# A hybrid decoder layer on one core: the samples' input projection computed inside the prompt's, and the samples' phase without its loop

## The chip, the core and the metric

The kernel runs on one core of one Trainium2 chip. The engines are TensorE (PE in the profile, its weight loads PEld), VectorE (DVE), ScalarE (ACT), GpSimd (POOL) and SyncE (SP), which issues most of the DMAs. Each runs its own list of instructions in order and meets the others at semaphores; the lists and the waits are written out by hand in this kernel. The metric is device time in microseconds, the median of several runs.

## What is computed

One decoder layer for a prompt of 2048 tokens and for 8 samples of 4 new tokens each (32 rows), with the same weights. D is 1024.

```
h = rmsnorm(x, g_norm)
proj = h @ w_in                       # 1024 x 10240
u_p, z_p, q, k, v, z_r, gates = split(proj)      # 1024, 1024, 1024, 1024, 2048, 2048, 2048
pooled = multi_scale_pool(u_p, pool_buf, ...)    # trailing means of 2, 4, 8, 16 rows, minus the row; grouped 256x256
y_pool = (pooled * silu(z_p)) @ w_branch_pool
o, s_new = retention(rope(q), rope(k) / 16, v, ret_state)      # 4 heads, 256 x 512 state each
y_ret = (groupnorm(o) * gn_ret * silu(z_r)) @ w_branch_ret
merged = sigmoid(gate_p) * y_pool + sigmoid(gate_r) * y_ret
y = rmsnorm(x + merged @ w_out, g_final)
```

The outputs are y for prompt and samples, the last 15 pool rows and the retention states of both. A sample starts from its own pool rows and states; the prompt from zeros.

## The kernel before

**First phase: the prompt's projection.** The 40 slices of 256 columns of w_in are *jobs* (`job_list`), done once for tokens 0 to 1023 (jobs 0 to 39, `j < NJ`) and once more for tokens 1024 to 2047 (jobs 40 to 79). Each job is a 2 x 2 block product done as seven block products (A11B11, A12B21, S2T2, S1T1, S3T3, S4B22, A22T4, in this order on TensorE). Operands are split in a high and a low part in fp32r; a product is 4 row blocks of three matmuls (`split_product`, lines 1064 to 1066: high by high, high by low, low by high), with a 128 x 128 piece of weights stationary and 512 tokens moving. ScalarE (`weight_high`, line 1482) and VectorE (`weight_low`) split the weights up to six products ahead, POOL forms the sums of weight blocks; ScalarE and VectorE `evict` the products from banks 0 to 5 into part_s, part_v and c_out. `product` counts finished products; the evictions of step i wait for product i.

k and v jobs also have to be transposed, which happens in the job after: `turn(j - 1, q)`, q = 0 to 3, follows the products 1 to 4 on TensorE, four transposes into bank 6 or 7 (`6 + q % 2`, line 1112); ScalarE (`turn_high`, line 1532) and VectorE (`turn_low`, line 1908) take them out in their steps i = q + 2, behind that step's eviction and weight split, into one of TURNED buffers; SP stores that. TensorE waits for `turn_lo` of the group before last (line 1108). `turn_lo` counts the groups taken out. In the last jobs of the first half the tokens of the second half are normalised and transposed through banks 6 and 7 as well, staged in HBM (x_d), and read back in job 39 (`x_load`, `x_new_high`, `x_new_low`).

**Second phase: the prompt's rest**, four blocks of 512 tokens: retention, pooling, the branches, w_out and the final norm. The change doesn't touch it.

**Third phase: the samples** (from line 859 on SP, 1311 on TensorE, 1706 on ScalarE, 2191 on VectorE, 1000 on POOL). After the prompt's last results are stored, x_sample and constants are loaded, x is normalised and transposed into sx with four copies of the 32 columns. A hardware loop runs over the four heads: panels of eight fp32 matmuls with sx stationary and 512 weight columns moving give q and k together (SQK), v (SV) and z_r (SZ); then rotation, scores, and a loop over the 8 samples in which the state is loaded, multiplied (line 1387), updated (line 1380, VectorE adds it to s_in), scaled on ScalarE and stored by POOL; then the group norm, the gate, and w_branch_ret (SBR). After the loop come panels for u, z_p and the gates (8 panels, line 1349), the pool windows on VectorE, the grouped mix, w_branch_pool and w_out. Weights go through a ring of 8 slots of 256 rows x 512 columns (s_w). An fp32 matmul appears as two records in the trace.

## Time and profile before

| | |
|---|---|
| time, median of 3 runs | 3215.37 us (3214.0 to 3220.16) |
| profiled execution | 3216.77 us, of which the span of instructions is 3215.2 us |
| mean granted TensorE clock | 0.975 of 2.4 GHz |
| TensorE busy | 3014.9 us, 94% of the span |
| VectorE, ScalarE, POOL busy | 57%, 36%, 22% |
| DMA | 582 MB, mean 181 GB/s |

A row of a timeline names start and length in us, engine, line, operation, out<-in and count, and in brackets the idle time before it with what ended it. A matmul's length is its latency; matmuls follow each other faster than that, so their pace is read from their starts. A window's row gives busy time of each engine with the number of instructions, the granted clock (PEclk), and the share and rate of DMA.

### The profile page before, as it was taken

To read this page: it belongs to the slowest core of one execution; us is meant where nothing else is said; L and a number is where in the kernel's file an instruction comes from. 1 tells how busy PE (TensorE), PEld (TensorE's weight loads), DVE (VectorE), ACT (ScalarE), POOL (GpSimd) and SP (SyncE) were. 2 spreads that over 40 slices of the span, in tenths; PEclk is the share of its full clock that TensorE was granted. 3 is DMA by queue.
4 is the path that set the end of the run, shared out by engine and by line. 5 is a ranking of instruction groups with operands and counts; after the bars stand their busy time and mean duration, and the time that the engine had idled before them with its cause. 6 is when DMAs were issued, how large, how long until landed. Compare 5 with 4: busy or idle time off the path is not lost.

```text
span 3215.2 us, 36287 instructions
## 1 busy us (share of the span) xinstructions
PE 3014.9 (94%) x13000; PEld 2314.8 (72%) x13000; DVE 1830.2 (57%) x2594; ACT 1152.7 (36%) x1892; POOL 713.1 (22%) x499
## 2 busy tenths in 40 slices
PE   6999999998899999999997999999999999969997
PEld 6888888876678888888876877777787777742222
DVE  7666667663354657676664665565666566623331
ACT  4444443434454444444432333332333333312210
POOL 3343434342232343434340000000000000001110
PEclk8999999999999999999998999999999999989999
DMA  4535353534544444444438445535645553557885
GB/s 128 206 119 198 126 189 132 183 111 158 158 155 131 170 157 164 151 170 145 171 107 301 178 174 209 223 138 217 232 158 195 212 223 117 180 186 283 283 310 193
DMA packets 297599, 582.06 MB, mean 181 GB/s; under 512 B 24840, under 2 KB 167688, under 8 KB 286255
## 3 DMA queue, kind: packets, MB, share of 16 engines
q1 hardware_dynamic: 292039, 562.73, 49.6%
q0 software_dynamic: 5392, 17.12, 1.4%
q8 instruction: 102, 1.67, 0.2%
q14 instruction: 66, 0.54, 0.1%
HBM read 410.63 MB, written 169.50 MB: 180 GB/s over the span
## 4 chain that ended last, share of the span: by engine, by line
PE 76%; DVE 8%; issue 8%; DMA 4%; ACT 2%; POOL 1%; SPq 1%; DVEq 0%; ACTq 0%; POOLq 0%
PE bank L1064 22%; PE bank L1066 21%; PE bank L1065 21%; PE bank L1349 7%; PE bank L1387 2%; PE bank L1112 1%; DMA raw<-in_w_out 1%; DMA raw<-in_w_branch_pool 1%; DMA xs<-in_x_prompt 1%; DVE z_in L2029 1%; DVE win_a L1768 1%; DVE wa_lo L1768 1%; PE bank L1059 1%; PE bank L1380 1%; DVE win_b L1768 1%
## 5 line engine op out<-in xcount | busy, mean ns | idle before, releaser
L1064 PE MATMUL bank<-xa_hi,wa_hi 128*128 128x512 f32 x2240 | 887.4, 396 | 16.2 <-ACT part_v L1494 7.4
L1066 PE MATMUL bank<-xa_hi,wa_lo 128*128 128x512 f32 x2240 | 877.2, 392 | 0.0
L1065 PE MATMUL bank<-xa_lo,wa_hi 128*128 128x512 f32 x2240 | 876.6, 391 | 0.0
L1064 PEld LDWEIGHTS bank<-xa_hi,wa_hi 128*128 128x128 f32 x2240 | 423.6, 189 | 102.9 <-issue 10.1
L1066 PEld LDWEIGHTS bank<-xa_hi,wa_lo 128*128 128x128 f32 x2240 | 423.2, 189 | 89.6
L1065 PEld LDWEIGHTS bank<-xa_lo,wa_hi 128*128 128x128 f32 x2240 | 423.9, 189 | 85.2
L1768 DVE TENSOR_TENSOR wa_lo<-w_raw,wa_hi 128x512 fp32r<-128x512 f32 x320 | 304.9, 957 | 193.8 <-ACT wa_hi L1482 192.8
L1768 DVE TENSOR_TENSOR wa_lo<-w_sum,wa_hi 128x512 fp32r<-128x512 f32 x240 | 191.6, 798 | 237.5 <-ACT wa_hi L1482 237.2
L1768 DVE TENSOR_TENSOR w_lo<-raw,w_hi 128x512 fp32r<-128x512 f32 (+1 forms) x288 | 180.7, 659 | 245.8 <-ACT w_hi L1588 245.8
L1482 ACT ACTIVATE wa_hi<-w_raw 128x512 fp32r<-128x512 f32 x320 | 201.0, 628 | 250.4 <-PE bank L1066 250.4
L1588 ACT ACTIVATE w_hi<-raw 128x512 fp32r<-128x512 f32 (+1 forms) x288 | 166.7, 603 | 307.6 <-PE bank L1066 142.3
L994 POOL TENSOR_TENSOR inv_std<-var_eps,half 128x2 f32<-128x2 f32 x32 | 25.7, 802 | 997.1 <-DVE var_eps L2014 997.1
L949 POOL TENSOR_TENSOR w_sum<-w_raw,w_sum 128x512 f32<-128x512 f32 x80 | 128.7, 1609 | 399.9 <-DVE wa_lo L1768 398.0
L1064 PE MATMUL bank<-og_hi,w_hi 128*128 128x512 f32 x512 | 204.5, 399 | 8.4 <-DVE z_in L2029 8.4
L1065 PE MATMUL bank<-z_lo,w_hi 128*128 128x512 f32 x512 | 202.9, 396 | 0.0
L1066 PE MATMUL bank<-og_hi,w_lo 128*128 128x512 f32 x512 | 201.6, 394 | 0.0
L1482 ACT ACTIVATE wa_hi<-w_sum 128x512 fp32r<-128x512 f32 x240 | 149.8, 626 | 124.2 <-PE bank L1066 115.2
L955 POOL TENSOR_TENSOR w_sum<-w_raw,w_sum 128x512 f32<-128x512 f32 x80 | 105.8, 1322 | 317.0 <-DVE wa_lo L1768 317.0
L1768 DVE TENSOR_TENSOR c_out<-bank,part_s 128x512 f32<-128x512 f32 x144 | 99.1, 688 | 111.1 <-PE bank L1066 94.8
L961 POOL TENSOR_TENSOR c_out<-c_out,tmp 128x1024 f32<-128x1024 f32 x48 | 118.0, 2458 | 182.2 <-ACT tmp L1526 182.2
L1349 PE MATMUL bank<-s_w,sx 128*32 128x512 f32 (+1 forms) x320 | 142.4, 604 | 2.6 <-DVE s_ext L2212 2.6
L951 POOL TENSOR_TENSOR w_raw<-w_raw 128x512 f32<-128x512 f32 x80 | 139.7, 1747 | 0.0
(238 smaller groups left out, 4625.7 us busy)
## 6 DMA issues: line engine op xcount, KB each, us to landing
w_raw<-in_w_in SPq DMA_DIRECT2D x80, 1024.0 KB, 5.2
v_d<-turned SPq DMA_DIRECT2D x64, 512.0 KB, 3.2
qk_s<-qk_d SPq DMA_DIRECT2D x32, 1024.0 KB, 6.9
v_s<-v_d SPq DMA_DIRECT2D x32, 1024.0 KB, 12.1
raw<-in_w_branch_ret SPq DMA_DIRECT2D x128, 256.0 KB, 3.5
s_w<-in_w_in SPq DMA_DIRECT2D x64, 512.0 KB, 4.9
tabs<-in_c_rope SPq DMA_DIRECT2D x16, 1024.0 KB, 5.5
qk_d<-high SPq DMA_DIRECT2D x32, 512.0 KB, 4.6
```

What stands on the lines that cost most here:

```text
L949: pool.tensor_tensor(w_sum[:, 1], b22, w_sum[:, 0], ALU.subtract).then_inc(w_summed, 1)
L951: pool.tensor_tensor(b12, b22, b12, ALU.subtract).then_inc(w_summed, 1)
L955: pool.tensor_tensor(w_sum[:, 1], b21, w_sum[:, 1], ALU.subtract).then_inc(w_summed, 1)
L961: pool.tensor_tensor(c_out[:, j % 2, t], c_out[:, j % 2, t], tmp[t][:], ALU.mult).then_inc(z_mul, 1)
L1064: pe.matmul(out, lh, rh, start=first, stop=False, skip_group_check=onto)
L1065: pe.matmul(out, lh, rl, start=False, stop=False, skip_group_check=onto)
L1066: return pe.matmul(out, ll, rh, start=False, stop=last, skip_group_check=onto)
L1349: mm = pe.matmul(banks[bank][0:lhs.shape[-1], at_col:at_col + width], lhs, s_w[:, n % SRING, k % 2, 0:width], start=first, stop=last)
L1387: mm = pe.matmul(banks[1][0:S, :], s_qm[:, a, q * S:(q + 1) * S], s_in[:, q, a, :], start=False, stop=q == SB - 1 and a == 1)
L1482: act.activation(wa_hi[:, n % SLOTS], src, ACT.Copy).then_inc(wa_hi_done, 1)
L1588: act.activation(w_hi[:, u % RING, 0:width], raw[:, u % RAW, 0:width], ACT.Copy).then_inc(w_hi_done, 1)
L1768: return dve.tensor_tensor(out, a, b_, op).then_inc(s, 1)
```

## The change

The 32 sample rows are normalised in job 38 and transposed into `sx`, now in fp32r with high and low rows (96 columns). In every job of the second half TensorE multiplies them with the split weights that lie there for the prompt: with B11 and B21 into columns 0 to 127 of bank 6, with B12 - B11 and B22 into columns 128 to 255. ScalarE copies the first product alone, then both sums, into sm_out, and SP stores that in HBM (sp_d, 96 x 384 for a job). Bank 6 is no longer free for turns from job 40 on, so these all go to bank 7. TURNED falls to 2 to make room.

In the samples' phase, now written out for the four heads, the panels on w_in are gone. SP loads the parts of q, k and v (each four times, for the 128 partitions) and of z_r, z_p, u and gates; VectorE and POOL add high to low rows and the first product to the second sum. u, z_p and gates of a head are handled inside the head. Constants of all heads are loaded at once, gn_ret is taken from the prompt's tile, the states of the next head are loaded as soon as this head's are scaled, the weight ring has 6 slots. The core of the diff:

```diff
-TURNED = 3
+TURNED = 2
...
+SROWS = 96
+SCOLS = 3 * P
+SRING = 6
...
+        def turn_bank(j, q):
+            return 6 + q % 2 if j < NJ else 7
...
@@ SP @@
-                    sp.wait_ge(x_turned, PROD * NS * PAIRS)
+                    sp.wait_ge(x_turned, PROD * NS * PAIRS + 1)
+                    sp.wait_ge(sx_ready, 1)
...
+            def store_sample(j):
+                sp.wait_ge(sm_copied, 2 * (j - NJ) + 2)
+                sp.dma_start(sp_d[j - NJ], sm_out[:]).then_inc(sm_stored, 16)
...
             for j in range(ALL):
+                if j > NJ:
+                    store_sample(j - 1)
                 if j + 2 < ALL:
                     weights(j + 2)
...
+            def load_parts(h):
+                if h >= 2:
+                    sp.wait_ge(s_dve.sem, s_dve.done("head", h - 1, None))
+                    sp.wait_ge(s_act.sem, s_act.done("head", h - 1, None))
+                for i, part in enumerate((SQ, SK, SV0, SV1)):
+                    for c in range(COPIES):
+                        sp.dma_start(s_p[h % 2][c * S:(c + 1) * S, i], job(h, part)).then_inc(s_p_in[h % 2], 16)
...
+            def load_states(h):
+                for q in seqs:
+                    if h:
+                        sp.wait_ge(s_act.sem, s_act.done("head", h - 1, f"scaled{q}"))
+                    src = io["state_ret"][0, q, h].rearrange("(k p) v -> p k v", p=P)
+                    sp.dma_start(s_in[:, q], src).then_inc(s_state_in[q], 16)
...
+            load_parts(0)
+            load_states(0)
...
+            load_rest(0)
+            for n in range(4):
+                load_pair(n)
+            for h in range(1, HEADS):
+                load_parts(h)
+                load_states(h)
+                load_rest(h)
+                for n in range(4 * h, 4 * h + 4):
+                    load_pair(n)
@@ POOL, in each head @@
+                pool.wait_ge(s_pt_in, 16 * 6 * (h + 1))
+                pool.tensor_tensor(part[:, :, 0], part[:, :, 0], part[:, :, 1], ALU.add).then_inc(s_pt_sum, 1)
+                pool.wait_ge(s_pt_sum, 2 * h + 1)
+                pool.tensor_tensor(part[:, :, 0, 2 * P:], part[:, :, 0, 2 * P:], part[:, :, 0, 0:P], ALU.add)\
+                    .then_inc(s_pt_sum, 1)
@@ TensorE @@
+                if j >= NJ and i in (A11B11, A12B21, S1T1, S4B22):
+                    mm = sample(j, i, s)
                 mm.then_inc(product, 1)
+
+            def sample(j, i, s):
+                n = j - NJ
+                if i == A11B11:
+                    pe.wait_ge(sx_ready, 1)
+                    if n:
+                        pe.wait_ge(sm_copied, 2 * n)
+                if i == A12B21:
+                    pe.wait_ge(sm_copied, 2 * n + 1)
+                out = banks[6][0:SROWS, 0:P] if i in (A11B11, A12B21) else banks[6][0:SROWS, P:2 * P]
+                for k in range(KH):
+                    x = sx[:, k + (0 if i in (A11B11, S1T1) else KH), :]
+                    pe.matmul(out, x, wa_hi[:, s, k, :], start=i == A11B11 and k == 0, stop=False, skip_group_check=True)
+                    mm = pe.matmul(out, x, wa_lo[:, s, k, :], start=False, stop=k == KH - 1, skip_group_check=True)
+                return mm
...
-                if n >= 2:
-                    pe.wait_ge(turn_lo, n - 1)
+                ahead = 2 if j < NJ else 1
+                if n >= ahead:
+                    pe.wait_ge(turn_lo, n - ahead + 1)
...
-                        mm = pe.transpose(banks[6 + q % 2][:, (2 * i + e) * P:(2 * i + e + 1) * P],
+                        mm = pe.transpose(banks[turn_bank(j, q)][:, (2 * i + e) * P:(2 * i + e + 1) * P],
...
@@ ScalarE, at the end of step i of job j @@
+                    if j >= NJ and i == A11B11:
+                        act.wait_ge(product, PROD * j + A11B11 + 1)
+                        if j > NJ:
+                            act.wait_ge(sm_stored, 16 * (j - NJ))
+                        act.activation(sm_out[:, 0:P], banks[6][0:SROWS, 0:P], ACT.Copy).then_inc(sm_copied, 1)
+                    if j >= NJ and i == A22T4:
+                        act.wait_ge(product, PROD * j + S4B22 + 1)
+                        act.activation(sm_out[:, P:], banks[6][0:SROWS, 0:2 * P], ACT.Copy).then_inc(sm_copied, 1)
@@ VectorE, samples @@
+            for h in range(HEADS):
+                part = s_p[h % 2]
...
+                st(part[:, :, 0], part[:, :, 0], part[:, :, 1], ALU.add)
+                wait("head", h, "p_sum0")
+                st(part[:, :, 0, 2 * P:], part[:, :, 0, 2 * P:], part[:, :, 0, 0:P], ALU.add)
+                wait("head", h, "p_sum1")
...
+                wait("head", h, "zp_sig", s_act)
+                w = slice(h * GW, (h + 1) * GW)
+                st(s_z[:, w], rest[:, 2, 0, P:], s_z[:, w], ALU.mult)
...
+                g = s_g[:, h, :].rearrange("p (j c) -> p j c", j=2)
+                st(g, rest[:, 4:6, 0, P:], s_gate_b[:, h, :].rearrange("p (j c) -> p j c", j=2), ALU.add)
```

## Rows read from the trace of the kernel before

**Rows 1.** The page, its chain that ended last, by engine.

```profile
PE 76%; DVE 8%; issue 8%; DMA 4%; ACT 2%; POOL 1%; SPq 1%; DVEq 0%; ACTq 0%; POOLq 0%
```

**Rows 2.** Windows by stage: stretch, length, busy us by engine (count), clock, DMA.

```profile
900.40:1697.30 796.90, 789.96 (x3560) 652.14 (x3559) 482.73 (x568) 332.84 (x552) 296.81 (x180) 1.00 0.44 151
2863.60:2898.30 34.70, 22.70 (x67) 10.93 (x68) 9.95 (x25) 4.13 (x7) 4.82 (x8) 0.74 1.00 330
2898.30:3108.50 210.20, 195.72 (x464) 58.57 (x464) 76.87 (x165) 46.39 (x52) 32.25 (x47) 0.94 0.83 289
3108.50:3164.00 55.50, 55.50 (x137) 14.46 (x135) 8.31 (x15) 4.23 (x7) 3.99 (x8) 1.00 0.84 287
```

**Rows 3.** Timeline of TensorE, split matmuls of 512 and of 256 columns.

```profile
1640.15 0.39 PE L1064 MATMUL bank<-xa_hi,wa_hi 128*128 128x512 f32 x1
1640.38 0.39 PE L1065 MATMUL bank<-xa_lo,wa_hi 128*128 128x512 f32 x1
...
2092.20 0.28 PE L1064 MATMUL bank<-qk_s 128*128 128x256 f32 x1
2092.32 0.28 PE L1065 MATMUL bank<-qk_s 128*128 128x256 f32 x1
```

**Rows 4.** Timeline, weight loads of 128 and of 32 columns.

```profile
2885.30 0.19 PEld L1349 LDWEIGHTS bank<-s_w,sx 128*128 128x128 f32 x1 [0.24 <-issue]
...
2920.09 0.11 PEld L1349 LDWEIGHTS bank<-s_w,sx 128*32 128x32 f32 x1 [0.32 <-issue]
```

**Rows 5.** Timeline of job 49, in which v job 48 is turned.

```profile
1084.16 0.60 PE L1112 MATMUL bank<-ident,c_out 128*128 128x128 f32 x4
1084.36 0.60 ACT L1494 ACTIVATE part_v<-bank 128x512 f32<-128x512 f32 x1 [2.58 <-PE bank L1066]
1086.12 0.68 DVE L1908 SCALAR_TENSOR_TENSOR turned<-bank,turned 128x512 fp32r<-128x512 f32 x1
...
1090.54 0.60 PE L1112 MATMUL bank<-ident,c_out 128*128 128x128 f32 x4
1091.28 0.58 ACT L1532 ACTIVATE turned<-bank 128x512 fp32r<-128x512 f32 x1
1092.02 0.68 DVE L1908 SCALAR_TENSOR_TENSOR turned<-bank,turned 128x512 fp32r<-128x512 f32 x1
```

**Rows 6.** Timeline of job 50, in which k job 49 is turned.

```profile
1105.09 0.60 PE L1112 MATMUL bank<-ident,c_out 128*128 128x128 f32 x4
...
1108.13 0.68 DVE L1908 SCALAR_TENSOR_TENSOR turned<-bank,turned 128x512 fp32r<-128x512 f32 x1
...
1108.96 0.63 PE L1112 MATMUL bank<-ident,c_out 128*128 128x128 f32 x4 [0.52 <-DVE turned L1908]
```

**Rows 7.** A stall of TensorE in job 77, and a window just behind it.

```profile
1651.23 0.47 PE L1064 MATMUL bank<-xa_hi,wa_hi 128*128 128x512 f32 x1 [2.75 <-ACT part_s L1498]
...
1652.80:1655.80 3.00, 3.00 (x9) 2.34 (x7) 1.62 (x3) 0.19 (x1) 0.88 (x1) 0.50 0.00 0
```

**Rows 8.** Timeline of the samples: head 2, and the first window add.

```profile
2998.14 14.00 PE L1349 MATMUL bank<-s_w,sx 128*128 128x512 f32 x32
...
3005.31 0.42 DVE L2194 TENSOR_TENSOR s_rot<-bank,s_cos 128x256 f32<-128x256 f32 x1 [6.38 <-PE bank L1349]
...
3008.91 2.19 DVE L2237 TENSOR_SCALAR s_km<-s_k,s_row 128x256 fp32r<-128x256 f32 x8
...
3014.64 1.90 PE L1387 MATMUL bank<-s_in,s_qm 128*32 128x512 f32 x4
...
3044.66 8.75 PE L1349 MATMUL bank<-s_w,s_ogt 128*32 128x512 f32 x16 [0.68 <-DVE s_ogt L2194]
...
3130.26 1.43 DVE L2194 TENSOR_TENSOR s_wa<-s_ext 128x1216 f32<-128x1216 f32 x1
```

**Rows 9.** DMA issues: out<-in, queue, count, KB each, median us to landing.

```profile
v_d<-turned SPq DMA_DIRECT2D x64, 512.0 KB, 3.2
```

**Rows 10.** Timeline of SP's queue, a constant's load.

```profile
2864.97 0.43 SPq L870 DMA_DIRECT2D s_sin<-in_c_sample_sin  x1
```

More of the change, by code:

```diff
@@ L437, in build @@
         s_w_in = [sem(f"s_w_in{i}") for i in range(SRING)]
-        s_w_used = sem("s_w_used")
+        s_p_in = [sem(f"s_p_in{i}") for i in range(2)]
+        s_pt_in = sem("s_pt_in")
+        s_w_used, s_pt_sum = sem("s_w_used"), sem("s_pt_sum")
         seqs = range(SB)
-        s_pow = Steps(sem("s_pow"), ["x"], ["o"], ["out"])
-        s_stored = Steps(sem("s_stored"), [], ["states"], [])
-        s_mm = Steps(sem("s_mm"), ["hist", "x_t"],
+        s_pow = Steps(sem("s_pow"), [], ["o"], ["out"])
@@ new lines, in load_parts, with load_rest @@
+            def load_parts(h):
[5 more added lines that the diff above has]
+                        sp.dma_start(s_p[h % 2][c * S:(c + 1) * S, i], job(h, part)).then_inc(s_p_in[h % 2], 16)
+            def load_rest(h):
+                if h:
+                    sp.wait_ge(s_dve.sem, s_dve.done("head", h - 1, "gate"))
+                    sp.wait_ge(s_act.sem, s_act.done("head", h, None))
+                gates = [sp_d[g if g < 2 * HEADS - 1 else NJ - 1][0:2 * S].rearrange("(r t) c -> t r c", r=2)
+                         for g in (2 * h, 2 * h + 1)]
+                for i, src in enumerate((job(h, SZ0), job(h, SZ1), job(h, SZP), job(h, SU), *gates)):
+                    sp.dma_start(s_pt[:, i], src).then_inc(s_pt_in, 16)
@@ L915, in _ @@
+            for n in range(4):
[6 more added lines that the diff above has]
+                    load_pair(n)
+            for n in range(SMIX, SPAIRS):
+                load_pair(n)
         @block.gpsimd
@@ L980, in _ @@
                         x_sums(n)
+                if j == NJ - 2:
+                    pool.wait_ge(x_var_ready, NS * PAIRS + 1)
+                    pool.tensor_tensor(x_inv[0:S, 0:1], x_var[0:S, 0:1], half[0:S, 0:1], ALU.pow).then_inc(x_pow, 1)
             if kind(ALL - 1) in ("z", "zp"):
@@ L997, in _ @@
             inverse_out(NB - 1)
-            for s in (s_pow, s_stored):
-                pool.sem_inc(s.sem, s.credit)
+            pool.sem_inc(s_pow.sem, 1)
             def inverse_std(part, h, name):
@@ L1322, in transposes, with unit, panel, front @@
                 return mm
-            pe.wait_ge(s_consts_in, 16 * 8)
-            pe.wait_ge(out_squared, KT * NB)
+            def unit(n, k, bank, lhs, first, last, at_col=0, width=512):
+                if k % 2 == 0:
+                    pe.wait_ge(s_w_in[n % SRING], 16 * (n // SRING + 1))
+                mm = pe.matmul(banks[bank][0:S, at_col:at_col + width], lhs, s_w[:, n % SRING, k % 2, 0:width],
+                               start=first, stop=last)
+                if k % 2:
+                    mm.then_inc(s_w_used, 1)
+            def panel(n0, bank, lhs):
+                for k in range(KT):
+                    unit(n0 + k // 2, k, bank, lhs[:, k, :], k == 0, k == KT - 1)
+            pe.wait_ge(out_squared, KT * NB)
+            pe.wait_ge(s_consts_in, 16 * 7)
+            def front(h):
+                pe.wait_ge(fills, 5)
+                wait("head", h, "rope5")
+                transposes(7, s_qk[0:S].rearrange("p s a f -> p (s a f)"), 4).then_inc(s_mm.sem, 1)
+                wait("head", h, "qk_t", s_act)
+                for a in range(2):
+                    mm = pe.matmul(banks[0][0:S, 0:S], s_qkt[:, 2 + a, :], s_qkt[:, a, :], start=a == 0, stop=a == 1)
+                mm.then_inc(s_mm.sem, 1)
             for kt in range(KT):
-                mm = pe.transpose(banks[kt // 4][0:16, (kt % 4) * P:(kt % 4 + 1) * P],
+                mm = pe.transpose(banks[2 + kt // 4][0:16, (kt % 4) * P:(kt % 4 + 1) * P],
                                   history[:, kt // 2, kt % 2, :], ident[:])
@@ L2299, in _ @@
                     ALU.mult, ALU.subtract)
-            for p, bank in enumerate((4, 5)):
-                w = slice(p * 512, (p + 1) * 512)
-                wait("tail", 0, f"z_sig{p}", s_act)
-                st(s_z[:, w], banks[bank][0:S, :], s_z[:, w], ALU.mult)
-            dve.wait_ge(s_gate_in, 32)
-            for k, (n0, bank) in enumerate(((SGP0, 7), (SGP1, 0), (SGR0, 2), (SGR1, 3))):
-                used(None, n0 + 4)
-                st(s_g[:, k, :], banks[bank][0:S, :], s_gate_b[:, k, :], ALU.add)
             for p in range(2):
```

384 lines of the change are left out of this document (182 added, 202 removed).

## Prediction

> **What bounds the kernel now.** First the chain that ended last [rows 1]: 76% of the span is TensorE's. The table of stages says which TensorE [rows 2]. In the second half of the prompt's projection (jobs 40 to 79, 796.9 us) it is busy for 789.96 us at a granted clock of 1.00, the full 2.4 GHz: there is no idle time there in which an added instruction could hide. The samples' phase is the last 351.6 us. Its four heads take 210.2 us, TensorE busy for 195.7 of it and DMA at 0.83; the 55.5 us after them are TensorE alone (u, z_p and gate panels); what is left, 51.2 us to the end, is the pool mix, w_branch_pool, w_out and the end. So the change takes work out of a phase bound by TensorE, with DMA close behind, and puts other work into a phase with no slack at all.
>
> **Added: 1280 small matmuls.** In each of 40 jobs, four of the seven products (A11B11, A12B21, S1T1, S4B22) get 4 x 2 matmuls: sx (96 columns) stationary, 128 columns of wa_hi or wa_lo moving. That is 32 a job, 1280 in all, and `product` now counts up behind them. No split matmul (fp32r) under 256 columns is in the trace. Those of 512 columns start 0.227 us apart, those of 256 columns 0.119 [rows 3]; the line through both gives 0.066 for 128, the lower end, and the 256-wide one itself is the upper end. Between them lies the weight load: a record of 128 stationary columns lasts 0.19 us, one of 32 columns 0.11 [rows 4], so 0.08 us for 96 more columns. I take it that loads that follow each other need that time each even though their latency overlaps, and it is more than the 0.053 that 128 moving columns take at 2.4 GHz. With the 0.012 that both widths show beyond their columns I take 0.092: 1280 x 0.092 = **117 us** (84 to 152), all on the path.
>
> The Trainium skill (TensorE: Matmul & The Clock Gate, section Back-to-back issue gap) gives about 81 ns for sustained pairs of weight load and 128-column matmul. By that the term would be 104 us and the forecast 13 us lower. No row of this case shows such a pair.
>
> **Added: a wait in every turn.** The k and v jobs are transposed on TensorE ("turn") during the next job: one group of four transposes behind each of products 1 to 4, into banks 6 and 7 in turn, TensorE waiting for the eviction of the group before last. From job 40 on bank 6 belongs to the samples, all groups go to bank 7, and TensorE waits for `turn_lo` of the group just before. What that eviction takes is in the trace. The group that follows product 1 is evicted by ScalarE in its step 2, and step 2 begins with the eviction of product 2. Product 2 is over for TensorE when the next group starts, at 1084.16; ScalarE begins part_v at 1084.36, and VectorE ends `turned` at 1086.12 + 0.68 = 1086.80 [rows 5]. The wait is then 2.64 us, and 0.15 until TensorE goes on, as the one such wait in the trace shows (1108.13 + 0.68 to 1108.96 [rows 6]): 2.8 us. The second wait has the same build (an eviction of product 3 stands ahead too). The third has no such eviction ahead: 1090.54 to 1092.02 + 0.68 is 2.16, so 2.3 us. Together 7.9 us for each of 8 v jobs. In a k job VectorE is busy with the rotation: 1105.09 to 1108.81 gives 3.9 us for the first wait; the others as above, less the 0.7 that TensorE loses there already (0.52 of it idle in [rows 6]): 8.3 us for each of 4. The sum is 63 + 33 = **96 us** (85 to 105). These waits don't shrink when TensorE is late, because ScalarE's step starts from the end of a product of TensorE. Everything behind the wait on TensorE's queue, the next product above all, stands still.
>
> **Added: the clock.** A stall of 2.75 us in job 77 is followed by a stretch at a granted clock of 0.50, the 1.2 GHz level, and seven of its matmuls take 0.43 instead of 0.23 us [rows 7]: 1.4 to 1.5 us. The change makes 36 stalls of 2.3 to 3.9 us. Not every one need bring a fall; I give it to two in three, 24 x 1.5 = **36 us** (0 to 54).
>
> **Small terms.** TensorE must find the copy of x1 B11 done before it adds to it in product 1, and that copy waits for the store of the job before. ScalarE's last copy comes about 2 us into a job (three evictions of 0.6), the store lands 3.2 us after its issue [rows 9] like other stores, and 0.6 more makes 6; TensorE asks at 2 x 2.72 + 0.74 = 6.2 us. I take **5 us** for 40 jobs (0 to 25). x_new's reload waits for sx_ready, one VectorE step in job 39: **1.5 us**. SP meets the store of the job before ahead of each weights load, which waits for the same step of ScalarE: nothing. TURNED falls from 3 to 2: a group's store, issued as `turned` ends at 1086.8, lands at 1090.0, and the group after next is written from 1091.28 [rows 5, 9]: nothing, 1 us of cover, and the stalls widen it. The preparation of sx in job 38 lies in idle time of ScalarE, VectorE and POOL; without that it would cost its chain of some 4 us. On POOL the sums of the six other parts stand ahead of a head's state stores; their loads are issued a stage earlier, and for head 0, where they may come late by a few us, ScalarE needs the first store only at its fifth scaling: nothing, with up to 5 us in the lower end of the saving below.
>
> **Removed: the samples' panels.** Stage by stage, since every panel was on TensorE's path. (1) To the first state matmul of head 0 it took 34.7 us [rows 2]. Now 23 loads are issued at about 0.45 us [rows 10], 10.4 us, land some 3 us later, then come the two sums (1536 and 512 columns; the window add of 1216 took 1.43 us [rows 8], so 1.8 + 0.7), then rotation to k masks, 3005.31 to 3011.1, 5.8 us, and mask and scores, 1.6 us: 23.3 us. Saves 11. (2) A later head now runs serially: adding y 0.7, sums 2.5, rotation to masks 5.8, scores 1.6, which is 10.6; then from the first state matmul to the last of w_branch_ret as before, 3014.64 to 3044.66 + 8.75, 38.8 us [rows 8], less 1.2 because the gate no longer waits for the Z panel, plus about 2.8 for a clock that falls in the two longer idle stretches: 51. Four heads: 40.6 + 3 x 51 = 194 instead of 210.2. Saves 16: the Q, K and V panels hid the rotation, and it comes out into the open. (3) The 55.5 us of panels become the transposes of s_u and the window chain, about 5.5. Saves 50. (4) The last stage loses 2 to a ring of six weight slots and a colder start. In all **75 us** less (45 to 95). The lower end: the states of the next head now load while this head's are stored, 8.4 MB in a loop of 20 us, which asks for 420 GB/s where the busiest stage moved 330 [rows 2].
>
> **Sum.** The profiled execution took 3216.77 us, its span 3215.2. 117 + 96 + 36 + 5 + 1.5 - 75 = +180, so 3397; the median of the runs shown, 3215.37, is 1.4 lower: **3395 us**, 5.6% slower.
>
> **Rivals.** (A) the sum above. (B) fp32r under 256 columns runs at fp32's rate. Two records of 512 columns make one fp32 matmul there, and 32 records take 14.00 us [rows 8], so 128 columns take 0.219: 1280 x (0.219 - 0.092) = 163 more, **3558**. For it: every split matmul of the kernel is 256 wide or wider. Against: the two widths that are there lie on one line with no sign of a step. (C) The heads become DMA bound at the lower end of the saving: 45 instead of 75, **3425**. For it 0.83 of DMA in these heads, against it the weight bytes that leave. (D) The other side: the second half is paced not by TensorE's matmuls but by the splitting and loading of weights, so that small matmuls and turn waits fall into time that TensorE has anyway. Then 117, 96 and 36 go and 3217 + 6.5 - 75 gives **3148**, faster. It decides once TensorE has about 75 us of idle time in those 797 us; [rows 2] leaves 7.
>
> **How the numbers follow.** A 0.75, B 0.10, C 0.12, D 0.03. The range takes in A's bounds, not all at the same end (84 + 96 + 15 + 2 - 90 gives 3322; 140 + 100 + 54 + 15 - 50 gives 3475) and C, and leaves B and D out: 3320 to 3475. Within 0.2%, about what a measurement of this kernel can tell from no change, the sum lands only where D holds in part: 0.01; faster 0.03, slower 0.96.
>
> **What would show it.** In the stages of the changed kernel: the second half near 1052 us with TensorE's own waits, VectorE's `turned` as releaser of L1112's successor at some 36 x 2.7 us; a job without turns at 19.04 + 2.9 = 22 us, a job with turns near 32; small matmuls 0.09 apart; the granted clock of that half below 1.00; the samples' phase near 277 us. Wrong would be: jobs with turns at 24 us (the waits are covered, take away 130), small matmuls 0.2 apart (B), heads over 55 us (C).

## The result, and the profile after

| | before | after |
|---|---|---|
| time, median | 3215.8 us (3214.0 to 3220.2) | 3423.7 us (3421.8 to 3427.1) |
| profiled execution, span | 3216.77, 3215.2 | 3424.85, 3423.0 |
| mean granted TensorE clock | 0.975 | 0.952 |

The change makes the kernel 6.4% slower: 1.0637, 95% interval 1.0621 to 1.0652. The forecast was 3395 with a range of 3320 to 3475. The chain that ended last, by engine, answers [rows 1]: TensorE's share falls, VectorE's and ScalarE's rise.

```profile
PE 71%; DVE 11%; issue 8%; DMA 4%; ACT 3%; SPq 1%; POOL 1%; ACTq 0%; DVEq 0%; POOLq 0%
```

The windows by stage answer [rows 2]; the first column is the stretch, the second its length, the last three are clock, DMA share and GB/s. In this order: second half of the projection, the prompt's rest, the samples up to the first state matmul, the four heads, the window chain, the rest.

```profile
907.50:1960.60 1053.10, 946.64 (x4840) 784.68 (x4839) 445.62 (x568) 352.36 (x632) 294.69 (x180) 0.96 0.35 121
1960.60:3131.60 1171.00, 1088.06 (x4907) 885.47 (x4906) 692.75 (x1156) 373.70 (x620) 29.64 (x36) 0.97 0.52 191
3131.60:3156.80 25.20, 6.30 (x26) 3.52 (x26) 11.02 (x25) 1.91 (x4) 1.59 (x3) 0.50 0.94 267
3156.80:3367.70 210.90, 135.57 (x304) 36.12 (x304) 102.78 (x178) 50.99 (x64) 61.03 (x53) 0.76 0.70 223
3367.70:3372.90 5.20, 0.61 (x9) 0.50 (x9) 5.01 (x11) 0.00 (x0) 0.00 (x0) 0.70 0.52 180
3372.90:3423.00 50.10, 34.64 (x96) 10.25 (x96) 9.09 (x14) 1.92 (x4) 1.14 (x2) 0.91 0.46 149
```

The two stages of the kernel before that [rows 2] leaves out, the prompt's rest and the end:

```profile
1697.30:2863.60 1166.30, 1081.59 (x4907) 880.14 (x4905) 691.54 (x1156) 373.79 (x622) 29.59 (x36) 0.98 0.52 192
3164.00:3215.20 51.20, 34.56 (x97) 9.94 (x95) 9.92 (x15) 2.54 (x5) 1.11 (x2) 0.87 0.43 147
```

So the 207.8 us between the two spans lie like this:

| stage | before | after | difference | forecast |
|---|---|---|---|---|
| up to job 40 | 900.4 | 907.5 | +7.1 | 0 |
| second half of the projection | 796.9 | 1053.1 | +256.2 | +255.5 |
| prompt's rest | 1166.3 | 1171.0 | +4.7 | 0 |
| samples | 351.6 | 291.4 | -60.2 | -75 |

In the second half TensorE was busy for all but 7 us; now it idles for 106, and this is what it waits for there (sum, times, longest), first the row for `turned` before the change, then the two rows after it:

```profile
PE bank L1112 <- DVE turned L1908: 2.1, 4, 0.5
```

```profile
PE bank L1181 <- DVE turned L1977: 89.9, 36, 2.9
PE bank L1161 <- ACT sm_out L1650: 14.5, 5, 3.5
```

L1112 and L1181 are `turn`, L1161 the first small matmul of a product. There were 36 stalls forecast, and there are 36. A run of small matmuls, which answers [rows 3], on TensorE's timeline:

```profile
1954.20 0.39 PE L1116 MATMUL bank<-xa_hi,wa_lo 128*128 128x512 f32 x1
1954.43 0.22 PE L1161 MATMUL bank<-wa_hi,sx 128*96 128x128 f32 x1
1954.49 0.25 PE L1162 MATMUL bank<-wa_lo,sx 128*96 128x128 f32 x1
1954.57 0.25 PE L1161 MATMUL bank<-wa_hi,sx 128*96 128x128 f32 x1
...
1954.99 0.25 PE L1162 MATMUL bank<-wa_lo,sx 128*96 128x128 f32 x1
1955.08 0.44 PE L1114 MATMUL bank<-xa_hi,wa_hi 128*128 128x512 f32 x1
1955.37 0.40 PE L1115 MATMUL bank<-xa_lo,wa_hi 128*128 128x512 f32 x1
```

They start 0.083 us apart, and the first matmul of the next product takes 0.29 instead of 0.23. A job without turns takes 22.05 us instead of 19.04. The Trainium skill (TensorE: Matmul & The Clock Gate, section Back-to-back issue gap) gives about 81 ns for such pairs; the trace agrees at these 96 stationary columns.

The three jobs that turn v, k and v in a row (49, 50, 51) took 20.95, 21.67 and 20.93 us before. Windows of them now:

```profile
1107.90:1141.00 33.10, 25.72 (x133) 21.13 (x132) 10.08 (x15) 8.74 (x17) 5.07 (x4) 0.95 0.26 84
1141.00:1176.30 35.30, 27.60 (x134) 22.50 (x134) 19.56 (x24) 10.72 (x19) 6.91 (x4) 0.90 0.26 94
1176.30:1217.50 41.20, 30.39 (x133) 24.69 (x132) 9.72 (x15) 8.85 (x17) 3.77 (x3) 0.83 0.37 132
```

The clock sinks from job to job, to 0.83. The third is worse than the forecast's 32 us for another reason too, which three queues on the timeline show:

```profile
1177.34 1.19 SPq L677 DMA_DIRECT2D qk_d<-high  x1
1178.57 1.21 SPq L678 DMA_DIRECT2D qk_d<-c_low  x1
1179.83 1.49 SPq L659 DMA_DIRECT2D sp_d<-sm_out  x1
1185.72 0.27 ACT L1650 ACTIVATE sm_out<-bank 96x128 f32<-96x128 f32 x1 [4.76 <-DMA sp_d<-sm_out]
1186.04 0.42 PE L1161 MATMUL bank<-wa_hi,sx 128*96 128x128 f32 x1 [3.42 <-ACT sm_out L1650]
```

```profile
sp_d<-sm_out SPq DMA_DIRECT2D x40, 144.0 KB, 2.0
```

SP issues the k job's last stores of 512 KB first. The samples' store comes 2 us late and lands 5.8 us after its issue began, where the 40 stores of its kind take 2.0 us in the median (last row: count, KB each, median us to landing). ScalarE may not overwrite `sm_out` before, and TensorE waits 3.42 us for ScalarE.

In the samples' phase the panels are gone, yet the heads take 210.9 us, no less than before (210.2). VectorE's two sums of the parts, head 0 first, then head 3 with POOL beside it:

```profile
3146.30 2.48 DVE L2280 TENSOR_TENSOR s_p<-s_p 128x1536 f32<-128x1536 f32 x2 [0.77 <-issue]
...
3312.01 5.03 POOL L1074 TENSOR_TENSOR s_pt<-s_pt 32x2304 f32<-32x2304 f32 x1 [10.34 <-DMA s_pt<-sp_d]
3313.66 7.20 DVE L2280 TENSOR_TENSOR s_p<-s_p 128x1536 f32<-128x1536 f32 x2
3317.12 3.20 POOL L1076 TENSOR_TENSOR s_pt<-s_pt 32x768 f32<-32x768 f32 x1
```

Alone the sums take 2.48 us; with POOL at work 7.20. And job 38, where the samples are normalised, took 22.83 instead of 19.04: ScalarE waits 5.46 us for a load of the samples' inputs, with the eviction that TensorE needs behind it on its queue.

```profile
866.86 1.05 ACT L1594 ACTIVATE sm_n<-sm_x 32x1024 f32<-32x1024 f32 x1 [5.46 <-DMA sm_g<-in_g_norm]
868.63 0.47 PE L1114 MATMUL bank<-xa_hi,wa_hi 128*128 128x512 f32 x1 [2.46 <-ACT part_v L1545]
```

### The profile page after: what moved, and what is told of

Its sections match the earlier page's. It is cut to its first block, busy times and chain, and to the rows that moved or that the text cites. A ratio compares the mean times of both kernels' runs of the same rounds, so it can differ in the third digit from the quotient of the medians.

```text
span 3423.0 us, 37655 instructions
## 1 busy us (share of the span) xinstructions
PE 3049.5 (89%) x13960; PEld 2410.9 (70%) x13960; DVE 1818.2 (53%) x2605; ACT 1172.8 (34%) x1978; POOL 733.3 (21%) x493
## 4 chain that ended last, share of the span: by engine, by line
PE 71%; DVE 11%; issue 8%; DMA 4%; ACT 3%; SPq 1%; POOL 1%; ACTq 0%; DVEq 0%; POOLq 0%
PE bank L1114 21%; PE bank L1116 20%; PE bank L1115 20%; PE bank L1403 2%; PE bank L1181 2%; PE bank L1162 2%; PE bank L1449 1%; PE bank L1161 1%; DMA raw<-in_w_out 1%; DVE wa_lo L1837 1%; DVE turned L1977 1%; DVE c_out L1837 1%; ACT wa_hi L1533 1%; DVE z_in L2115 1%; DMA sp_d<-sm_out 1%
## 5 line engine op out<-in xcount | busy, mean ns | idle before, releaser
L1114 PE MATMUL bank<-xa_hi,wa_hi 128*128 128x512 f32 x2240 | 908.0, 405 | 14.6 <-ACT part_v L1545 10.3
L1115 PE MATMUL bank<-xa_lo,wa_hi 128*128 128x512 f32 x2240 | 888.7, 397 | 0.0
L1116 PE MATMUL bank<-xa_hi,wa_lo 128*128 128x512 f32 x2240 | 888.3, 397 | 0.0
L1114 PEld LDWEIGHTS bank<-xa_hi,wa_hi 128*128 128x128 f32 x2240 | 433.0, 193 | 100.2 <-issue 11.1
L1115 PEld LDWEIGHTS bank<-xa_lo,wa_hi 128*128 128x128 f32 x2240 | 431.5, 193 | 84.0
L1837 DVE TENSOR_TENSOR wa_lo<-w_raw,wa_hi 128x512 fp32r<-128x512 f32 x320 | 275.9, 864 | 243.6 <-ACT wa_hi L1533 242.8
L1837 DVE TENSOR_TENSOR wa_lo<-w_sum,wa_hi 128x512 fp32r<-128x512 f32 x240 | 182.3, 760 | 349.1 <-ACT wa_hi L1533 348.8
L1181 PE MATMUL bank<-ident,c_out 128*128 128x128 f32 x384 | 65.7, 298 | 92.0 <-DVE turned L1977 92.0
L1001 POOL TENSOR_TENSOR w_sum<-w_raw 128x512 f32<-128x512 f32 x80 | 122.2, 1527 | 90.5 <-DVE wa_lo L1837 90.5
```

The costliest lines, as they stand in the source:

```text
L1001: pool.tensor_tensor(w_sum[:, 0], b12, b11, ALU.subtract).then_inc(w_summed, 1)
L1114: pe.matmul(out, lh, rh, start=first, stop=False, skip_group_check=onto)
L1115: pe.matmul(out, lh, rl, start=False, stop=False, skip_group_check=onto)
L1116: return pe.matmul(out, ll, rh, start=False, stop=last, skip_group_check=onto)
L1181: mm = pe.transpose(banks[turn_bank(j, q)][:, (2 * i + e) * P:(2 * i + e + 1) * P], c_out[:, j % 2, t, e, tile * P:(tile + 1) * P], ident[:])
L1837: return dve.tensor_tensor(out, a, b_, op).then_inc(s, 1)
```

## The experiments

Each time is compared with the kernel before, run on the same chip in the same session (its median there was 3222.2 for e1 to e4, 3216.1 for e5 to e8, 3220.9 for e9 and e10, 3221.1 for e11); so ratios are compared, not times.

| run | edit of the changed kernel | time, us | ratio to before, 95% interval |
|---|---|---|---|
| after | none | 3423.7 | 1.0637, 1.0621 to 1.0652 |
| e1_turn_first | groups taken out a step earlier | 3287.8 | 1.0192, 1.0165 to 1.0218 |
| e2_one_of_eight | one small matmul of eight | 3328.9 | 1.0326, 1.0274 to 1.0377 |
| e3_pool_after | POOL behind VectorE's sums | 3432.9 | 1.0650, 1.0625 to 1.0675 |
| e4_before_one_bank | kernel before, turns in bank 7 alone | 3346.5 | 1.0387, 1.0344 to 1.0430 |
| e5_filled_waits | matmuls in the waits | 3382.7 | 1.0514, 1.0479 to 1.0549 |
| e6_64_rows | 64 stationary columns | 3400.1 | 1.0558, 1.0529 to 1.0586 |
| e7_k_stores_early | k's stores on SP | 3406.2 | 1.0593, 1.0563 to 1.0622 |
| e8_pool_in_loop | POOL behind VectorE's front | 3410.3 | 1.0603, 1.0578 to 1.0627 |
| e9_repaired | e1, e6, e8 and two more | 3221.2 | 0.9997, 0.9983 to 1.0010 |
| e10_two_queues | e9, constants on ScalarE's queue | 3219.8 | 0.9994, 0.9983 to 1.0005 |
| e11_gate_early | e10, gate and pool rows reordered | 3204.1 | 0.9947, 0.9929 to 0.9965 |

**The turns: one bank, or the order.** ScalarE and VectorE alike:

```diff
-                    if j and kind(j - 1) in ("k", "v") and 2 <= i < 6:
-                        turn_high(j - 1, i - 2)
+                    at = 1 if j > NJ else 2
+                    if j and kind(j - 1) in ("k", "v") and at <= i < at + 4:
+                        turn_high(j - 1, i - at)
```

> The changed kernel, and in the second half a group of transposes is taken out of bank 7 at the end of the step before (ScalarE and VectorE do it before they wait for the next product, not behind that product's eviction). All groups stay in bank 7. Theory (the wait is one of order: the eviction stands behind a product that ends only when TensorE wants the next group): TensorE's 36 waits for turned, 89.9 us, fall below 8 us, the half-clock stretches behind them go with them (about 20 us), jobs with turns take 24.6 to 26 us where they took 31.7 to 41, and the time is about 3314 us (3300 to 3325). Rival 1 (one bank is too few in any order, since transposes, ScalarE and VectorE in turn take 2.2 us): the waits stay above 50 us in sum, 3370 or more. Rival 2 (the waits go, the clock loss has another cause): 3334 or more with the clock of the second half still at 0.96.

Waits of TensorE and the window of the second half:

```profile
PE bank L1181 <- DVE turned L1978: 9.3, 4, 2.3
PE bank L1161 <- ACT sm_out L1651: 2.9, 1, 2.9
```

```profile
909.60:1831.20 921.60, 907.15 (x4840) 759.17 (x4840) 446.44 (x569) 353.20 (x633) 295.56 (x180) 1.00 0.40 138
```

The second half is 131.5 us shorter: 80.6 of waits for `turned`, 11.6 of waits for `sm_out` (the k job's stores go out earlier too), and the other 39 with a clock back at 1.00. The first job of a group of three with turns takes 23.8 us instead of 31.7 (jobs 57, 65 and 73). The bank is the same one; the wait was a matter of what stands ahead of the eviction. The four waits left are in the jobs that turn k, where VectorE rotates. It went further than expected (3300 to 3325), since the waits for `sm_out` went as well and 39 us instead of about 20 came with the clock.

**The turns without the samples.** The kernel before, with bank 7 alone in the second half (`turn_bank` as in the change):

```diff
-                if n >= 2:
-                    pe.wait_ge(turn_lo, n - 1)
+                ahead = 2 if j < NJ else 1
+                if n >= ahead:
+                    pe.wait_ge(turn_lo, n - ahead + 1)
...
-                        mm = pe.transpose(banks[6 + q % 2][:, (2 * i + e) * P:(2 * i + e + 1) * P],
+                        mm = pe.transpose(banks[turn_bank(j, q)][:, (2 * i + e) * P:(2 * i + e + 1) * P],
```

> The kernel before; in the second half all transposes go to bank 7 and TensorE waits for the group just before. Nothing of the samples is moved. Theory (the single bank alone makes the stalls, and the stalls alone make the half-clock stretches): 36 waits of 2.1 to 2.9 us, 88 us in sum, and 10 to 25 us of clock, second half 895 to 912 us instead of 796.9, 3216 + 98 to 113 = 3314 to 3329. Rival 1 (the stalls need the longer products of the samples): under 50 us of waits, below 3270. Rival 2 (stalls of this length leave the clock alone and the loss came with the small matmuls): 3216 + 86 = 3302 with the clock at 1.00.

```profile
902.90:1817.10 914.20, 816.20 (x3560) 664.64 (x3559) 483.10 (x569) 333.56 (x552) 296.50 (x180) 0.97 0.38 132
```

```profile
PE bank L1116 <- DVE turned L1912: 93.0, 36, 3.7
```

From 796.9 to 914.2 us is 117; 90.9 of that are more waits (93.0 against 2.1), the rest, 26, comes with a clock of 0.97. Neither rival holds: the stalls need no small matmuls, and they bring the clock down by themselves. The second half came out 2 us over the range, the time, on that chip, at 3346 further over.

**Is the clock the waits' doing?** The added matmuls write into the bank of the samples' sums, so the samples' results of this kernel are not to be used; copies, stores and waits are as they were.

```diff
+                if j >= NJ and q:
+                    for _ in range(20):
+                        pe.matmul(banks[6][0:SROWS, 2 * P:], sx[:, 0, :], xa_hi[:, 0, 0, 0:2 * P], start=True, stop=True,
+                                  skip_group_check=True)
                 if n >= ahead:
```

> The changed kernel with 20 matmuls of 256 columns, whose result is not used, in front of each of the 36 waits for turned, into the free half of bank 6: 20 x 0.119 = 2.4 us, so TensorE works through nearly the whole of a wait of 2.1 to 2.9 us that lasts as long as before. Theory (the half-clock stretches come from TensorE's idling in these waits): the granted clock of the second half goes from 0.96 to 0.98 or more, the excess of 6 to 9 us in jobs 50, 51, 58, 59, 66, 67, 74, 75 over their waits and matmuls goes but for what the waits for sm_out bring, 15 to 25 us less in all: 3400 to 3410. Rival (the excess is other work that comes late, or the clock has another cause): the clock stays at 0.96 and the time at 3424 or, where the added matmuls outlast the shortest waits, 3430.

```profile
908.10:1925.50 1017.40, 997.46 (x5559) 844.66 (x5559) 445.32 (x568) 351.81 (x632) 294.46 (x180) 1.00 0.37 125
```

The groups are taken out no earlier than before (TensorE still waits 6.0 us for `turned`, 24 times, behind the added matmuls), yet the second half is 35.7 us shorter, and the clock is 1.00 over the half. Two short stretches at 0.50 are left, at the waits for `sm_out` in jobs 51 and 59. 2.7 us of the gain are shorter waits for `sm_out` (11.8 instead of 14.5); 33 us were clock, more than the 15 to 25 expected. TensorE does more here and the kernel is faster.

**The small matmuls.** Seven of eight left out:

```diff
-                for k in range(KH):
-                    x = sx[:, k + (0 if i in (A11B11, S1T1) else KH), :]
-                    pe.matmul(out, x, wa_hi[:, s, k, :], start=i == A11B11 and k == 0, stop=False, skip_group_check=True)
-                    mm = pe.matmul(out, x, wa_lo[:, s, k, :], start=False, stop=k == KH - 1, skip_group_check=True)
-                return mm
+                x = sx[:, 0 if i in (A11B11, S1T1) else KH, :]
+                return pe.matmul(out, x, wa_hi[:, s, 0, :], start=i == A11B11, stop=True, skip_group_check=True)
```

> The changed kernel with one of the eight small matmuls of a product left in (1120 of 1280 left out, so the samples' projection is incomplete); copies, stores, waits and banks as they are. Theory (each small matmul costs its 0.083 us on TensorE's path and the switch to them 0.1 a product): jobs without turns go from 22.05 to 19.04 + 4 x (0.08 + 0.1) = 19.8 us, the sum is 1120 x 0.083 = 93 us less, 3331 (3320 to 3340), turn waits unchanged at 88 to 92 us. Rival (the matmuls fill time in which something else is awaited): less than 70 us come back, and the waits for turned or for sm_out grow by the rest.

A job without turns takes 19.55 us: 2.50 less for 28 matmuls, 0.089 each with what they cost the next product. The waits for `turned` stay (92.4 us). The second half gives back 85 us, not the 100 that 1120 x 0.089 makes: the jobs with turns, shorter in matmuls, lose more to the clock (0.95 over the half; job 49 even takes 33.95 instead of 33.14). Two timed runs only, 23 us apart, so the trace counts here, not the ratio.

Then 64 columns instead of 96:

```diff
-SROWS = 96
+SROWS = 64
...
-                    for k in (0, 2):
+                    for k in (0,):
...
```

> The changed kernel with 64 columns of sx stationary instead of 96 (the third group of 32 is a copy that nobody reads); 128 columns of weights move as before. Theory (the weight load sets the pace of 0.083 us, since 128 moving columns alone take 0.053 at 2.4 GHz): the small matmuls come 0.055 to 0.066 us apart, 1280 x 0.017 to 0.028 = 22 to 36 us less, 3388 to 3402. Rival (a fixed cost of an instruction or the moving columns set it): they stay 0.083 apart and the time stays at 3424, the stores of the samples being a third smaller without effect.

```profile
1930.96 0.22 PE L1162 MATMUL bank<-wa_lo,sx 128*64 128x128 f32 x1
1931.02 0.22 PE L1161 MATMUL bank<-wa_hi,sx 128*64 128x128 f32 x1
1931.08 0.22 PE L1162 MATMUL bank<-wa_lo,sx 128*64 128x128 f32 x1
```

0.060 us apart, where 96 columns gave 0.083, with the same 128 moving columns: at 96 the load of the stationary columns sets the pace, as the theory said. A job without turns falls to 21.33; the second half is 26 us shorter.

**SP's queue.** The high and low stores of the first block behind the second group of transposes:

```diff
                         sp.dma_start(dst, turned[:, n % TURNED].bitcast(F32)).then_inc(t_stored[n % TURNED], 16)
+                        if what == "k" and q % 2:
+                            rest(q // 2)
...
```

> The changed kernel; of a k job's eight stores on SP the two high and low stores of the first block are issued behind the second group of transposes instead of all four behind the fourth, so less stands ahead of the samples' store of the next job. Theory (TensorE's wait of 3.4 us for sm_out in jobs 51, 59 and 67, and of 2 us in job 75, is SP's queue: the samples' store of the job before is issued 2 us late behind four stores of 512 KB and lands 4 us after that, and the next copy into sm_out waits for it): these waits fall from 12.5 us to under 4, and with the clock lost behind them 12 to 18 us come back, 3406 to 3412. Rival (the store is late because the copy before it is late): the waits stay, 3424.

```profile
PE bank L1191 <- DVE turned L1987: 89.9, 36, 2.9
PE bank L1171 <- ACT sm_out L1660: 6.8, 4, 2.7
```

The second half is 15 us shorter, as expected. The waits in jobs 67 and 75 (3.5 and 2.4 us) are gone; those in jobs 51 and 59 fall from 3.4 and 3.5 us to 2.1 and 1.8, so part of SP's delay remains there. That is 3.9 us for the four, under the 4 expected. The fifth wait, in job 40, has no k job ahead of it (1.7 us in the changed kernel, 2.7 here).

**VectorE beside POOL.** First try: POOL waits until VectorE has done its sums.

```diff
                 pool.wait_ge(s_pt_in, 16 * 6 * (h + 1))
+                pool.wait_ge(s_dve.sem, s_dve.done("head", h, "p_sum1"))
```

> The changed kernel; POOL's sums of a head's z, u and gate parts wait until VectorE has done its own sums of the q, k and v parts. Theory (the two engines slow each other when they add large tiles at the same time: VectorE took 2.48 us in head 0, where POOL was idle, and 7.20 in heads 1 to 3, where POOL ran 5.03 + 3.20 beside it): VectorE's two adds take 2.5 us in every head, each of heads 1 to 3 is 4.7 us shorter, 3410 (3406 to 3414). Rival 1 (VectorE's adds are slow because the states and parts land in SBUF at 346 GB/s): they still take 7, 3424. Rival 2 (the adds shorten, but POOL's come too late for the gate): the time comes back as a wait of ScalarE for s_pt, 3420 to 3430.

The timeline at head 3:

```profile
3317.18 2.46 DVE L2281 TENSOR_TENSOR s_p<-s_p 128x1536 f32<-128x1536 f32 x2
...
3319.80 5.19 POOL L1075 TENSOR_TENSOR s_pt<-s_pt 32x2304 f32<-32x2304 f32 x1 [15.11 <-DVE s_p L2281]
3320.02 7.19 DVE L2281 TENSOR_TENSOR s_rot<-s_p,s_sin 128x256 f32<-128x256 f32 x2
...
3325.07 1.86 POOL L1077 TENSOR_TENSOR s_pt<-s_pt 32x768 f32<-32x768 f32 x1
```

The sums take 2.46, as expected, and nothing is gained (the heads even take 218.7 us instead of 210.9): the loss has moved to the rotation, where two multiplications that take 0.75 us alone last 7.19, until POOL is through. That tells more than the expectation had: the two engines don't slow each other, one waits for the other's whole instruction. The first multiplication ends 0.3 us after POOL's first sum, the second 0.3 us after POOL's second. In the changed kernel POOL waits too: its second sum takes 3.20 us there and 1.79 alone (e8). The Trainium skill says so (SBUF — State Buffer, section SBUF: two separate sides: a VectorE operation with two SBUF inputs and a GpSimd operation that reads SBUF lock each other out for the whole instruction); the trace agrees. So POOL belongs where VectorE has nothing to do, behind its whole front:

```diff
+                pool.wait_ge(s_dve.sem, s_dve.done("head", h, "v_low"))
```

> The changed kernel; POOL's sums of a head wait until VectorE has ended the whole front of the head (v_low), so they run while TensorE multiplies the first states and VectorE is idle for 7.2 us. Theory (VectorE and POOL exclude each other on large tiles, so wherever POOL's 7 us lie on VectorE's front they lengthen it: behind the sums they moved into the rotation, which took 8 us instead of 2): the sums take 2.5 and the rotation 2 us in each of heads 1 to 3, the way from the last of w_branch_ret to the first state matmul falls from 20.8 us to about 14, 3 x 5 to 7 us less in all: 3403 to 3410. Rival (POOL's sums then come too late for the gate or delay the first state stores): the gain is given back behind the loop over the states, 3420 to 3430.

The four heads, VectorE's rotation in head 3, and TensorE's idle time ahead of that head's front (10.25 us in the changed kernel):

```profile
3153.80:3351.40 197.60, 138.98 (x305) 36.60 (x304) 86.88 (x179) 50.98 (x64) 57.72 (x53) 0.77 0.75 238
```

```profile
3303.64 0.75 DVE L2281 TENSOR_TENSOR s_rot<-s_p,s_sin 128x256 f32<-128x256 f32 x2
```

```profile
3305.67 0.61 PE L1397 MATMUL bank<-ident,s_qk 32*128 32x32 f32 x4 [5.52 <-DVE s_qk L2281]
```

13.3 us less in the heads, a little under the 15 to 21 expected; from one head's first state matmul to the next's are 55.2, 51.0 and 51.2 us (61.4, 55.9 and 54.8 in the changed kernel). The kernel's whole gain over the changed one is 0.0034, 11 us. The rival (the gain is given back behind the loop) doesn't hold.

**The losses together.** Besides e1, e6 and e8, the order on VectorE in e9 (TensorE's `front(h + 1)` lies between the two halves of w_branch_ret):

```diff
+                if h + 1 < HEADS:
+                    rotated(h + 1)
                 wait("head", h, "zp_sig", s_act)
...
+                if h + 1 < HEADS:
+                    masked(h + 1)
                 for p in range(2):
+                    if p and h + 1 < HEADS:
+                        scored(h + 1)
```

> The changed kernel with what the runs so far point to: groups taken out a step earlier (second half), 64 stationary columns, POOL's sums behind VectorE's front; and two edits more: VectorE and TensorE do a head's rotation, masks and scores inside the w_branch_ret matmuls of the head before (TensorE's transposes and scores between the two halves of it), and in the last but one job of the first half ScalarE squares the samples two steps later, so the wait for their load no longer stands ahead of an eviction. Theory (the losses are separate and add up): 136 to 143 us for the order of the turns, 28 for the rows, 13 for POOL, 3 x 8 to 9 for the front of the heads (from the last of w_branch_ret to the first state matmul 11.1 falls to about 2 to 3 us), 3 for job 38: 3424 - 209 = 3215 us, level with the kernel before (0.993 to 1.007). Rival 1 (the front costs in the w_branch_ret matmuls what it saves ahead of the states, since they wait for it in the middle): 3240. Rival 2 (states and parts become what the heads wait for, 16.8 MB in a shorter time): a head stays at 48 us or more, 3235.

From one head's w_branch_ret to the next one's states, on TensorE:

```profile
3080.07 1.02 PE L1423 MATMUL bank<-s_w,s_ogt 128*32 128x512 f32 x2
3081.02 1.04 PE L1457 MATMUL bank<-s_v_whole,s_sc 32*32 32x512 f32 x2
3081.99 1.48 PE L1469 MATMUL bank<-s_in,s_qm 128*32 128x512 f32 x3
```

There is no gap left, the heads take 161.6 us instead of 210.9, and the clock in them is 0.86 instead of 0.76. Job 38 takes 20.57. Neither rival holds. The whole is level with the kernel before, as the sum said (0.993 to 1.007), though not term by term: the second half gives back 152 us where 164 to 171 were forecast, the heads 49 where the two terms for them made 37 to 40. That the errors cancel is luck.

In e10 the seven constants go out on the other queue:

```diff
-                sp.dma_start(out, src, allow_slow_non_contiguous=True).then_inc(s_consts_in, 16)
...
+                act.dma_start(out, src, allow_slow_non_contiguous=True).then_inc(s_consts_in, 16)
```

> As e9_repaired, and the seven constants of the samples are issued on ScalarE's queue, so that SP issues head 0's parts at once. Theory (head 0's start of 25 us is SP's issuing one load after another at 0.46 us: seven constants and 16 parts before VectorE can begin): the parts land 3.5 us earlier and the first state matmul comes 3 to 4 us earlier, 3211 us. Rival (the transposes of the old pool rows and VectorE's copies of them stand ahead anyway, or the landing and not the issue is what is awaited): no more than 1 us.

The rival holds. The parts are issued 3.5 us earlier, but the constants land 2 us later for it, and VectorE does the copies of the old pool rows first and then the sums (rows below). The first state matmul comes 26.3 us after SP's first load, where e9 had 25.2; the heads are 4.4 us shorter (157.2), and the ratio moves by 0.0003, 1 us.

```profile
2989.61 1.22 DVE L2322 COPY s_ext<-bank 128x480 f32<-128x480 f32 x2 [22.14 <-PE bank L1409]
...
2991.94 2.46 DVE L2308 TENSOR_TENSOR s_p<-s_p 128x1536 f32<-128x1536 f32 x2
```

The last run, e11, takes those copies off the path of head 0's start, and the updates and scalings off the path of a head's gated output. VectorE's order at the end of a head:

```diff
-                for q in (6, 7):
-                    add_update(q)
-                wait("head", h, "z_sig", s_act)
...
-                st(og, rest[:, 0:2, 0, P:], og, ALU.mult)
                 wait("head", h, "z_silu")
                 wait("head", h, "normed", s_act)
                 st(s_og[:], s_norm[:], s_og[:], ALU.mult)
+                add_update(6)
```

> As e10_two_queues, with two more moves in the samples' phase. (1) ScalarE's sigmoids of z and VectorE's product with z lie inside the loop over the states, and the product with the normed output comes ahead of VectorE's last two state updates, so the transposes of the gated output no longer wait behind four updates and three scalings (7.1 us of TensorE idle a head). (2) Head 0's sums and rotation come ahead of the copies of the old pool rows, and its z and gate parts are loaded ahead of its states. Theory (each of these is on the path now): 4 us for each of four heads and 4 to 5 us of head 0's start of 25 us, 3220 - 20 = 3200 us, 0.992 to 0.996 of the kernel before. Rival 1 (the heads are by then bound by their transfers, 10 MB in 34 us): a head stays at 38 us and only head 0's start comes back, 3215. Rival 2 (the states' scalings and stores, now later, hold up the loads of the next head): a head longer than 40 us, 3225 or more.

The heads' window, and VectorE's sums in head 0:

```profile
2996.80:3146.90 150.10, 125.97 (x304) 33.74 (x303) 88.12 (x181) 51.42 (x64) 55.10 (x50) 0.89 0.95 314
```

```profile
2986.36 2.48 DVE L2332 TENSOR_TENSOR s_p<-s_p 128x1536 f32<-128x1536 f32 x2 [22.55 <-DMA s_p<-sp_d]
```

This version is 0.5% faster than the kernel before (0.9929 to 0.9965), within what was expected, but the two moves brought less than their share. The heads take 150.1 us instead of 157.2 in e10, 7 us where 16 were expected: from one head's first state matmul to the next's are 41.6, 37.4 and 37.6 us, about where rival 1 had them, and DMA's share is 0.95. The first state matmul comes 24.3 us after SP's first load instead of 26.3, 2 us where 4 to 5 were expected: with the copies out of the way VectorE waits for the parts to land. The heads look bound by their transfers by now; no run has tested that.

## Why the prediction was right, point by point

The mechanisms of the second half were the right ones but for the wait for `sm_copied`, and the runs show each. That the half's sum came within 1 us (255.5 forecast, 256.2 measured) is luck: +3, -8, -3 and +10 us in four terms cancel. The time came out 29 us above the forecast of 3395, mainly because of the samples' phase (15 us) and of stages that were forecast at nothing (12).

**The small matmuls, 117 us (84 to 152).** 40 x (22.05 - 19.04) = 120. The choice between the ends was right for the reason given: e6 shows that the load of the stationary columns sets the pace. The pace is 0.083, below the 0.092 taken, and each run of eight also costs the product behind it 0.1 us, which the prediction had not. The two errors cancel, which again is luck. The Trainium skill's 81 ns (TensorE: Matmul & The Clock Gate, section Back-to-back issue gap) is nearer the measured pace; the estimate of 104 us made from it lacks the cost of 0.1 us too and would have been further off. Rival B (fp32's rate) falls with the first small matmul.

**The turn waits, 96 us (85 to 105).** 89.9 less the 2.1 that were there: 88, in 36 stalls of 2.1 to 2.9. The build-up from [rows 5] and [rows 6], from the end of a product to ScalarE's eviction to `turned`, gave 2.8, 2.8 and 2.3; the stalls of job 49 are 2.62, 2.62 and 2.14. Its reason, that ScalarE's step starts from the end of a product, is what e1 confirms by removing it. In the jobs that turn k the first group waits 2.94 us, where 3.9 was taken.

**The clock, 36 us (0 to 54).** 256.2 - 120 - 88 - 14.5 leaves some 33; e5 measures 33. The mechanism read from [rows 7], one stall, was the right one: the clock record of this half has 20 stretches at 0.50, at some 1.7 us lost in each, where 24 falls of 1.5 us were taken. That the falls are not even (job 49, the first of three, is at 0.95, the third at 0.83) was not foreseen.

**The wait for `sm_copied`, 5 us (0 to 25).** 14.5, of it 12.8 in jobs 51, 59, 67 and 75. This step failed in its cause: the store was taken to be issued where ScalarE copies, 3.2 us before it lands [rows 9]. In these four jobs it is issued behind the k job's stores on SP and lands 4.8 to 5.9 us after its issue begins. The prediction looked at what SP meets ahead of a weights load, not at what stands ahead of the samples' store.

**Job 38: nothing, 4 us without cover.** It cost 3.8: the cover was not there. ScalarE is idle in that job, but it waits, with an eviction behind it, for a load that lands late; with the samples squared two steps later (e9), job 38 takes 20.57. The 1.5 us for x_new's reload can't be told apart.

**The samples, -75 us (45 to 95).** -60. Stage by stage: the start 9.5 less (11 forecast), the panels behind the heads 50.3 (50), the end 1.1 less (2 more), and the heads, where 16 were forecast, nothing. The step that failed is "sums 2.5": VectorE needs up to 7.2 for them, and where the sums escape POOL, the rotation doesn't. POOL's sums were weighed as a place in POOL's queue, at a price of nothing, not as something that VectorE's instructions wait for. With POOL out of the way (e8) the later heads take 51 us, the forecast's figure, and the phase 278.6 us where the forecast had 277.

**The rivals.** The measured 3424 is rival C's 3425, but not by its mechanism. Its sign (heads over 55 us) was nearly met: the later heads took 57, 55 and 55 us. Yet they moved 223 GB/s at a share of 0.70, and e8 shortened them without moving a byte less. Rival D (TensorE not the pace) would have shown jobs with turns near 24 us; they took 32 to 41.

**Not in the sum:** the prompt's rest, 4.7 us longer with the same instructions and a clock of 0.97 instead of 0.98, and 2.7 us in jobs 34 to 36. In the runs the prompt's rest varied by some 15 us at clocks of 0.97 and 0.98; what sets it there stays open.

## What to carry to other kernels

A buffer that is no longer doubled need not cost much waiting: put its eviction ahead of the wait for the next product, not behind that product's eviction (e1 left 4 waits of 36). Here 36 stalls, and the clock that they cost, made 121 of the 208 us. Before work goes to an engine "that has time", look at what the other engines do at the same time, and at what stands in the queue in front of it: POOL's idle time was not free for VectorE, and SP's and ScalarE's queues were not free for a store and a load. Moving work off a bound phase into one without slack pays only if the moved form is cheaper: here the small matmuls cost 120 us and the samples' phase gave back 60, and it took the overlap inside the new phase to turn that.

## What was unexpected of the hardware

Work that nobody needs made the kernel faster: 720 matmuls in the waits kept the granted clock at 1.00 and the second half 35.7 us shorter (e5). Two VectorE instructions that take 0.75 us took 7.19 while POOL ran its sums (e3). The load of 32 stationary columns more costs 0.023 us per matmul (0.083 against 0.060) where 128 columns move.
